# Moving a conv, its statistics and an output projection one unit later in a fused encoder block on eight cores

**Profiler page.** How to read it: one execution, slowest core, us unless ns; L and a number is a source line. 1 busy time by engine, 2 the same in 40 slices (tenths; PEclk the granted TensorE clock), 3 DMA queues, 4 the chain that set the end, 5 groups by cost and what they waited for, 6 DMA issues and landing times.

```text
span 1704.7 us, 25540 instructions; the slowest of 8 cores (1697.5 to 1704.7 us)
## 1 busy us (share of the span) xinstructions
PE 1456.6 (85%) x7992; PEld 657.2 (39%) x7992; DVE 896.6 (53%) x1755; ACT 859.9 (50%) x1376; POOL 488.9 (29%) x413
## 2 busy tenths in 40 slices
PE   1136649689999899989999899989998999989996
PEld 1123214344444344434444344434443444434443
DVE  2023423465349634775368643964377535963782
ACT  1132344464357741775366544774277536661771
POOL 1000013473015400552035300641045202630570
PEclk9568868799999999999999999999999999999999
DMA  9957344997985337544565437633754447524542
GB/s 209 188 179 158 68 84 107 197 191 177 231 250 186 137 136 212 162 149 161 149 193 180 148 124 210 193 126 142 199 184 152 149 142 196 173 99 162 176 173 83
DMA packets 126116, 278.47 MB, mean 163 GB/s; under 512 B 55200, under 2 KB 84768, under 8 KB 101664
## 3 DMA queue, kind: packets, MB, share of 16 engines
q1 hardware_dynamic: 68256, 253.25, 46.0%
q0 software_dynamic: 57728, 23.60, 12.4%
HBM read 241.18 MB, written 40.89 MB: 165 GB/s over the span
## 4 chain that ended last, share of the span: by engine, by line
PE 55%; DVE 14%; ACT 14%; issue 10%; DMA 5%; POOL 1%; SPq 1%; DVEq 0%; ACTq 0%; POOLq 0%
PE ps L403 38%; PE ps L520 16%; ACT mx L556 3%; DVE acc L789 2%; DVE acc L785 2%; DMA ring<-w_out 2%; DMA ring<-w_in 2%; ACT bb L639 2%; DVE xb L689 1%; ACT L567 1%; DVE vt L734 1%; DVE ed L810 1%; ACT acc L642 1%; ACT acc L534 1%; ACT y L607 1%
## 5 line engine op out<-in xcount | busy, mean ns | idle before, releaser
L403 PE MATMUL ps<-y,ring 128*128 128x512 bf16 (+1 forms) x3680 | 818.1, 382 | 52.0 <-DVE y L689 27.8
L403 PEld LDWEIGHTS ps<-y,ring 128*128 128x128 bf16 x3680 | 358.6, 100 | 495.2 <-issue 102.8
L861 POOL TENSOR_TENSOR acc<-acc,bb 128x510 f32<-128x510 f32 x176 | 224.0, 1273 | 926.1 <-DVE acc L785 920.1
L520 PE MATMUL ps<-g,ring 128*128 128x512 bf16 x1408 | 310.4, 379 | 0.0
L840 POOL TENSOR_TENSOR g<-acc 128x510 bf16<-128x510 f32 x176 | 223.7, 1273 | 5.6 <-ACT acc L534 5.5
L520 PEld LDWEIGHTS ps<-g,ring 128*128 128x128 bf16 x1408 | 137.7, 98 | 166.2
L689 DVE SCALAR_TENSOR_TENSOR y<-xb,vecs_s,st_r 128x512 bf16<-128x512 f32 (+1 forms) x144 | 90.6, 701 | 171.8 <-ACT st_r L570 171.8
L556 ACT ACTIVATE mx<-xb 128x512 bf16<-128x512 f32 (+1 forms) x208 | 106.3, 590 | 127.1 <-PE ps L403 100.3
L637 ACT ACTIVATE acc<-ps,vecs_s 128x510 f32<-128x510 f32 x176 | 137.1, 779 | 29.4 <-PE ps L403 19.5
L792 DVE SCALAR_TENSOR_TENSOR acc<-ps,vecs_s,acc 128x510 f32<-128x510 f32 x176 | 131.7, 748 | 19.0 <-DVE acc L789 0.9
L642 ACT ACTIVATE acc<-ps,vecs_s 128x510 f32<-128x510 f32 x176 | 138.2, 785 | 1.6 <-PE ps L403 1.6
(11 more groups left out here) (73 smaller groups left out, 971.4 us busy)
## 6 DMA issues: line engine op xcount, KB each, us to landing
ring<-scr SPq DMA_DIRECT2D x167, 1024.0 KB, 5.0
scr<-ring SPq DMA_DIRECT2D x23, 1024.0 KB, 9.0
ash<-a SPq DMA_DIRECT2D x128, 135.0 KB, 6.2
xb<-xT SPq DMA_DIRECT2D x32, 512.0 KB, 6.2
outT<-xb SPq DMA_DIRECT2D x64, 256.0 KB, 6.3
ring<-w_up POOLq DMA_DIRECT2D x44, 256.0 KB, 12.8
ring<-w_in POOLq DMA_DIRECT2D x4, 1024.0 KB, 36.0
ring<-w_down POOLq DMA_DIRECT2D x4, 1024.0 KB, 15.7
```

Of the source, the lines that this page charges most:

```text
L403: mm = pe.matmul(out, lhsT, rhs, start=(i == 0), stop=(i == len(pairs) - 1))
L520: mm = pe.matmul(psb[b][:, :], rv[:, c, i * 128:(i + 1) * 128], g[:, f0 + c, :], start=f0 + c == 0, stop=f0 + c == NFC - 1)
L861: pool.tensor_tensor(out=ag[:, 2:TT], in0=ag[:, 2:TT], in1=bbuf[jj % 2][:, 2:TT], op=ALU.add).then_inc(p_add, 1)
```

**Starting point.**

- Time, median of 3 runs: 1706.01 us (1704.19 to 1707.97)
- Profiled execution: 1706.37 us
- Its span, slowest core: 1704.7 us (cores 1697.5 to 1704.7)
- PE (TensorE) busy: 1456.6 us, 85%
- DVE (VectorE) busy: 896.6 us, 53%
- ACT (ScalarE) busy: 859.9 us, 50%
- POOL (GpSimd) busy: 488.9 us, 29%

**Task.**

```python
y = rms_norm(h, mix_norm_g)                                  # norm "g1"
z = y @ w_in + b_in                                          # 2048 columns: value, gate, u, v ("in" 0..2 and "invv")
a = value * sigmoid(gate)
a = causal_dwconv(a, conv_w, conv_b)                         # width 31, 512 channels ("conv", 4 chunks)
out_a = silu(layer_norm(a, ln_g, ln_b))                      # statistics "st2", the rest "lna"
v = layer_norm(gelu(v))
out_b = gelu(u) * (tril(W_s) @ v + b_s)                      # 128-token blocks, 8 heads ("vln", "sp")
h = h + concat[out_a, out_b] @ w_out                         # "out" 4 and 5
y2 = rms_norm(h, ffn_norm_g)                                 # norm "g2"
gate, val = split(causal_dwconv(y2 @ w_up, width 3))         # "up", 2 x 2816 columns
h = h + (silu(gate) * val) @ w_down                          # "dn"
return rms_norm(h, final_norm_g)                             # norm "g3"
```

**Modification.** The four conv chunks, which hang behind slots 6, 7 (two) and 8, hang one each behind slots 6 to 9. The statistics (st2) and lna move from slot 8 to slot 10, the last up unit; the halves of the output projection move from slots 10 and 11 to 11 and 12, behind the first two down units; norm "g2" of nxt, norm "g1" and the input projection of far move one slot later each. The last quarter of the input projection, "invv", moves from slot 16 to slot 0 of the next tile, behind its first up unit. No stage is added or taken away, and no instruction changes.

```diff
             if nxt <= NT:
+                put(0, ("invv", nxt))
                 put(1, ("vln", nxt))
                 put(2, ("cev", nxt))
         if nxt <= NT:
             for ch in range(4):
                 put(3 + ch, ("sp", nxt, ch))
-            put(6, ("conv", nxt, 0))
-            put(7, ("conv", nxt, 1), ("conv", nxt, 2))
-            put(8, ("conv", nxt, 3), ("st2", nxt), ("lna", nxt))
-            put(10, ("out", nxt, 4))
-            put(11, ("out", nxt, 5))
+            for ch in range(4):
+                put(6 + ch, ("conv", nxt, ch))
+            put(10, ("st2", nxt), ("lna", nxt))
+            put(11, ("out", nxt, 4))
+            put(12, ("out", nxt, 5))
             n2 = norm_order("g2", nxt)
             if far <= NT:
                 n1 = norm_order("g1", far)
-                put(12, n1[0])
-                put(12, n1[1], n1[2], n1[3], n2[0])
-                put(13, n2[1], ("in", far, 0))
-                put(14, n2[2], n2[3], ("in", far, 1))
-                put(15, ("in", far, 2), ("shift", far))
-                put(16, ("invv", far))
+                put(13, n1[0], n1[1], n1[2], n1[3], n2[0])
+                put(14, n2[1], ("in", far, 0))
+                put(15, n2[2], n2[3], ("in", far, 1))
+                put(16, ("in", far, 2), ("shift", far))
             else:
-                put(12, n2[0])
-                put(13, n2[1])
-                put(14, n2[2], n2[3])
+                put(13, n2[0])
+                put(14, n2[1])
+                put(15, n2[2], n2[3])
```

**Forecast.** TensorE was taken to set the time, with only its few waits per tile to win: 8.7 - 6.8 - 3.5 = -1.6 us a tile, -11 us over seven tiles, about 1695; predicted 1696 us, 8 in 10 between 1682 and 1714.

**Outcome.** Run time went up by 1.7%.

The changed kernel takes 1.017 times as long as the kernel before (95% interval 1.0139 to 1.0201): about 1735 us against 1706 us.

A forecast was written before the change was run, and what follows sets the result against it.

The forecast's parts named there:

- the sentence that took invv, the last quarter of the input projection, as neutral: Next tile's start: invv behind the first up unit was taken as neutral, with no term in the sum.
- The projection's wait: Output projection, one down unit after the statistics: new wait of 6.9 us plus about 1.8 of slow matmuls, 8.7 a tile.
- The chain from the copy of the mean to the last silu: VectorE and ScalarE steps between statistics and output projection: forecast to take 11.4 us.
- 4.4: Microseconds from TensorE's end of an up unit to VectorE's end of that unit and its edge work.
- The 5 us wait at the conv's statistics: Statistics behind the last conv chunk: 5.01 us wait and slow matmuls (3.57 us, not 1.8) both go, 6.8 us a tile.
- The wait of the sums of g2: Sums of g2, held 2.02 us by ScalarE: the longer unit in between leaves some 0.3 us of wait.
- the 3.5 us a tile: Gain at the g2 sums: most of the 2.02 us wait and 1.8 us of slow matmuls behind it.
- the forecast's own part: The forecast's terms per tile: 8.7 us added at the projection, 6.8 removed at the statistics, 3.5 removed at g2.
- -1.6: Forecast net change in us a tile: 8.7 - 6.8 - 3.5.
- the gain of 11 us: Forecast total gain over seven tiles, giving about 1695 us.
- The strongest way to the other side: The g2 wait stays, ScalarE coming later to its squares: each tile gains 1.9 us in time, 1719 us; slower had 0.28.

**Why the prediction was wrong.**

The prediction was 1696 us (1682 to 1714), 57% for faster. The kernel became 1.7% slower, about 1735 us.

**Main cause.** The step that failed is the sentence that took invv, the last quarter of the input projection, as neutral behind the next tile's first up unit. With invv alone put back to the last down unit, the changed kernel went from 1735 us to a median of 1710.5 us, 1.0039 times the kernel before by the mean of its executions. The kernel before with nothing but invv moved took 1.0115 times as long as without, 20 us more. So this one move makes 20 to 25 of the 29 us. PE's work for it is the same in both places. What differs is what stands ahead of it in ScalarE's list: invv's gelus came behind eight squares of the last norm, 4.25 us, and a table load of 1.28 us; VectorE waited 5.77 us for the first gelu with its sum ready, then the emptying of the following up units was late, and PE waited for free banks from the end of the fourth up unit on, 22.3 us in six tiles where the kernel before has 1.6. With those squares cut to 16 of 512 tokens (0.95 us in all) and every order kept, the idle time fell to 2.46 us and the waits to 7.9 us. Before, invv ran behind the last down unit, where ScalarE had been idle for 8.13 us. What the order of squares and gelus costs apart from their length, and what the table loads cost, no run shows.

The Trainium skill (PSUM — Partial Sum Buffer, Engine vs sequencer instructions) states that the queues of ScalarE and VectorE are strictly first in, first out. The trace agrees: the sum was ready at 1067.8 us and the gelu began at 1072.83, behind squares whose sums PE takes only at 1078.20.

**The projection's wait: right mechanism, mis-sized term.** The prediction gave the output projection a new wait of 6.9 us for the last silu of the conv's layer norm, since only one down unit lies between, and 1.8 us of slow matmuls behind it: 8.7 us a tile. The trace has 8.68 us of wait, and the 32 matmuls behind it took 9.55 us in one tile and 8.53 in the next instead of 7.07; over six tiles wait and slow matmuls make 10.1 to 11.6 us, 10.8 in the mean. The chain from the copy of the mean to the last silu was as read, 11.3 us. The other part was too small: VectorE ends the last up unit's work and its edge columns 5.9 us after PE, not 4.4, which had been read at an earlier up unit of the kernel before. Here the first two edge products took 0.87 and 1.30 us where that place had 0.18 and 1.25, and VectorE came to them 0.9 us later.

**The gains: nearly right.** The 5 us wait at the conv's statistics and the slow matmuls behind it are gone in every tile, as forecast. The wait of the sums of g2 fell from 2.0 us to 0.28, as forecast to 0.3; the slow matmuls behind it had been in only some tiles (sums of 2.4 to 2.6 us in some, 1.89 in others), so the 3.5 us a tile were somewhat high, since one tile was taken for all; with 1.7 us less wait and 1.8 us of slow matmuls in three tiles of five it is 2.8. A gain that the forecast did not have is the 1.0 us that PE waited ahead of invv for VectorE behind the last down unit.

**The sum.** With the measured terms the forecast's own part is +10.8 - 6.8 - 2.8 = +1.2 us a tile instead of -1.6, and +0.2 with the 1.0 us ahead of invv. The changed kernel with invv put back shows that part by itself: 3.5 us above the kernel before by medians and 7 by its ratio, with an interval that reaches to no change. So the gain of 11 us was not there, and invv's 20 to 25 us came on top; together they make the measured 29.

**What the new wait is worth.** It is the largest single wait of the changed kernel, 52 us in six tiles, but most of it replaces the wait it removed. With the statistics placed one up unit earlier, still a whole up unit behind the last conv chunk, both waits are gone, a wait of 2.1 to 2.3 us for a bank stands in their place, and the kernel took 0.9846 times the kernel before; with invv back as well, 0.9719, 1660 us. Statistics moved by one slot instead of two are what would have paid.

The strongest way to the other side named in the prediction, that the g2 wait stays, did not happen; the loss came from a place where it saw none.

**What to carry to other kernels.**

When a stage moves in a common list, follow it on every engine, not only on the one that sets the time: read what stands ahead of it in the list of the engine that does its elementwise steps, and whether that engine was idle there before (here 8.13 us). A stage in which two engines take turns blocks both for its whole length (9.7 us here), so it belongs where both have slack. A chain of elementwise steps between two matmul stages needs a measured distance in time on both sides: too few units ahead of it gave a wait of 5 us, too few behind it one of 8.7, and one unit's shift removed both but for 2.3 us.

**What the runs showed of the hardware.**

A wait of PE can cost more than its length, since the matmuls behind it may run at a lower clock. After the 5.19 us wait at the statistics of the kernel before, the granted clock of the next 5.4 us was 0.50, the lower level of 1.2 GHz; after the 8.68 us wait of the changed kernel the next 9.4 us were granted 0.73. The windows' columns are the stretch, its length, busy time of PE, PEld, DVE, ACT and POOL with instructions, granted clock, DMA share and GB/s; first the kernel before, then the changed one:

```profile
1129.61:1135.00 5.39, 5.39 (x13) 1.92 (x14) 2.67 (x4) 0.89 (x1) 0.39 (x1) 0.50 0.01 3
```

```profile
985.48:994.87 9.39, 9.34 (x31) 3.69 (x33) 2.06 (x3) 0.00 (x0) 0.00 (x0) 0.73 0.01 2
```

Waits of about 2 us were followed by a lower clock in some tiles and not in others (the sums of g2 took 2.37 us after one and 1.89 after the next), and so it was behind the waits of 1.2 to 1.7 us that invv's move brought: of six tiles of the changed kernel, three had the fifth up unit granted 0.78 to 0.81 (24 matmuls in 6.75 us in one), three 1.00 (24 in 5.34 us). The slower ones lost little by it, since the next wait for a bank was then 0.2 us or none instead of 1.5 to 1.6.

The move of invv also added twelve table loads, 1.28 us each, though the change writes no new instruction: ScalarE has 1388 instructions instead of 1376, because the gelus of invv no longer follow the other gelus of the input projection but stand between silus. The Trainium skill (ScalarE: Activation LUTs, What ACT_TABLE_LOAD costs) gives 1.283 us for the load and with a drain about 2.66 us for a switch. The load agrees; here the first gelu began 1.29 us after its load began, and the load 0.02 us after the last square ended, so no drain shows beside it, and the measurement decides.
